# Token tiles and the first key/value pieces first, and sums of squares by columns of the transposed tokens

## The edit

The DMA order becomes: the token tiles with the first key and value piece, query pieces between the later tiles, conv pieces after them, and of the token-major rows only the core's own 128 (for the residual). The first pair's keys and values are accumulated as the tiles arrive; the first quarter of both pieces and the first tile come in parts of their own. The core's own columns are scaled out of the token tiles by GpSimd. ScalarE squares each tile, VectorE adds the squares over the tiles, TensorE sums them over the partitions (`token_sums`), and the roots of all tokens are taken in two GpSimd instructions and spread in three groups. Query, conv and the first pair's scores and scan come after that; the taps on VectorE and GpSimd start later, and the first scores are no longer among the second pair's steps.

```diff
-            if p == 1:
-                steps = {
-                    ("k", 0): [("z", 0), ("vt", 0, 0), ("vt", 0, 1)],
-                    ("k", 1): [("vt", 0, 2), ("split", 4)],
-                    ("k", 2): [("wt", 0, 0), ("wt", 0, 1)],
-                    ("v", 0): [("av", 0, 0), ("av", 0, 1), ("wt", 0, 2), ("wt", 0, 3)],
-                    ("v", 1): [("split", 5), ("av", 0, 2), ("wt", 0, 4), ("z", 1)],
-                    ("v", 2): [("av", 0, 3), ("av", 0, 4)],
-                }[kind, g]
...
             steps = steps_after(*unit)
             if kind == "k":
 
-                steps.insert(1 if steps[0][0] == "z" else 0, ("keys", p, g))
+                steps.insert(0, ("keys", p, g))
...
         def unit_bank(i):
-            return (5, 6, 0, 1, 2, 3, 4)[i] if i <= FIRST else (i - FIRST - 1) % 2
+            return (5, 6, 0, 1, 2, 3)[i] if i < FIRST else (i - FIRST) % 2
+
+        CONV_BANKS = (0, 1, 5, 6)
...
-        RB_GROUPS = [(0, 2), (2, 6), (6, XT)]
+        RB_GROUPS = [(0, 4), (4, 8), (8, XT)]
...
-            def load_x(t):
-                r = tile_rows(t)
-                if t == 0:
-                    sp.dma_start(h[:, :], window[0:P, :]).then_inc(x_loaded[2], 16)
-                    return
-                if t >= 3:
-                    sp.wait_ge(x_sumsq, t - 1)
-                sp.dma_start(xn_ring[0:r, (t - 1) % 2, :], window[t * P:t * P + r, :]).then_inc(x_loaded[(t - 1) % 2], 16)
-
             def load_xt(k):
                 if k >= XR:
-                    sp.wait_ge(xt_lo, k - XR + 1)
+                    sp.wait_ge(xt_lo, xt_count(k - XR))
+                    sp.wait_ge(squared, k - XR + 1)
+                    sp.wait_ge(own_scaled, k - XR + 1)
                 sp.dma_start(xt_raw[:, k % XR, :], window_t[:, k, :]).then_inc(xt_loaded[k % XR], 16)
...
-            def load_own(q):
-                ks = slice(q * KD // QUARTERS, (q + 1) * KD // QUARTERS)
-                sp.dma_start(x_own_t[:, ks, :], window_t[:, ks, 0:OWN]).then_inc(own_loaded[q], 16)
-
-            def load_first(q):
-                cols = slice(q * PIECE // QUARTERS, (q + 1) * PIECE // QUARTERS)
-                done = first_loaded[q] if q < QUARTERS - 1 else loaded(0)[0]
-                sp.dma_start(raw_of(0)[:, cols], weights[0][:, cols]).then_inc(done, 16)
+            def load_head(n):
+                sp.dma_start(raw_of(n)[:, 0:HEAD], weights[n][:, 0:HEAD]).then_inc(head_loaded[n], 16)
+
+            def load_tail(n):
+                sp.dma_start(raw_of(n)[:, HEAD:PIECE], weights[n][:, HEAD:PIECE]).then_inc(loaded(n)[0], 16)
 
             sp.dma_start(par[:, :], params).then_inc(par_loaded, 16)
-            for q in range(QUARTERS):
-                load_own(q)
-                load_first(q)
-            for n in range(1, 3):
+            load_head(0)
+            for g, (c0, n) in enumerate(GROUPS):
+                sp.dma_start(xt_raw[:, 0, c0:c0 + n], window_t[:, 0, c0:c0 + n]).then_inc(xt0_loaded[g], 16)
+                if g == 0:
+                    load_head(1)
+            load_xt(1)
+            load_tail(0)
+            load_tail(1)
+            load_xt(2)
+            load_xt(3)
+            for k in range(4, KD):
+                load_piece(k - 2)
+                load_xt(k)
+            for n in range(KD - 2, FIRST_PAIR + QC):
                 load_piece(n)
-            load_x(0)
-            for n in range(3, 5):
-                load_piece(n)
-            load_x(1)
-            for n in range(5, NR + 1):
-                load_piece(n)
-            load_xt(0)
-            for n in range(NR + 1, QC + 2):
-                load_piece(n)
-            load_xt(1)
-            for k in range(2, KD):
-                load_xt(k)
-                load_x(k)
-            load_x(KD)
-            for n in range(QC + 2, QC + SPLITS):
+            sp.dma_start(h[:, :], window[0:P, :]).then_inc(h_loaded, 16)
+            for n in range(FIRST_PAIR + QC, QC + SPLITS):
...
-            for t in range(XT):
-                r = tile_rows(t)
-                some_taps((0, 0, 1, 1, 1, 1, 1, 0, 0)[t])
-                pool.wait_ge(x_sumsq, t + 1)
-                inverse_root(sumsq[0:r, t:t + 1], 1.0 / D, r, t, root[0:r, t:t + 1], (x_var, 1), (x_root, t + 1))
+            pool.wait_ge(par_loaded, 16)
+            for k in range(KD):
+                pool.wait_ge(*xt_arrived(k, 0))
+                pool.tensor_scalar(x_own_t[:, k, :], xt_raw[:, k % XR, 0:OWN], g1[:, k:k + 1], None, ALU.mult).then_inc(own_scaled, 1)
+            pool.wait_ge(x_var, 2)
+            pool.tensor_tensor(root[:, 0:XT - 1], var[:, 0:XT - 1], half[:, :].to_broadcast([P, XT - 1]), ALU.pow).then_inc(x_root, 1)
+            r = tile_rows(XT - 1)
+            pool.tensor_tensor(root[0:r, XT - 1:XT], var[0:r, XT - 1:XT], half[0:r, :], ALU.pow).then_inc(x_root, 1)
...
-            POOL_TAPS_AT = (4, 4, 0, 0)
+            POOL_TAPS_AT = {(1, 0): 1, (1, 1): 1, (1, 2): 4, (2, 0): 1, (2, 1): 1, (2, 2): 3}
+            some_taps(2)
             for step in ORDER:
                 if step[0] == "keys":
                     keys_lo(*step[1:])
-                elif step[0] == "z":
-                    some_taps(POOL_TAPS_AT[step[1]])
+                    some_taps(POOL_TAPS_AT.get(step[1:], 0))
...
-            def square(t):
-                r = tile_rows(t)
-                if t:
-                    act.wait_ge(x_loaded[(t - 1) % 2], 16 * ((t + 1) // 2))
-                    act.wait_ge(x_sumsq, t)
-                else:
-                    act.wait_ge(x_loaded[2], 16)
-                src = xn_ring[0:r, (t - 1) % 2, :] if t else h[:, :]
-                act.activation(junk[0:r, :], src, ACT.Square, accum_out=sumsq[0:r, t:t + 1]).then_inc(x_sumsq, 1)
+            def square(k):
+
+                if k == 0:
+                    act.activation(square_sum[:, :], xt_raw[:, 0, :], ACT.Square).then_inc(squared, 1)
+                    return
+                if k >= 3:
+                    act.wait_ge(summed, k - 2)
+                act.activation(squares[:, k % 2, :], xt_raw[:, k % XR, :], ACT.Square).then_inc(squared, 1)
...
+            act.wait_ge(par_loaded, 16)
+            first_part_hi(0, 0)
+            for g, (c0, n) in enumerate(GROUPS):
+                act.wait_ge(*xt_arrived(0, g))
+                act.activation(ht_hi[:, 0, c0:c0 + n], xt_raw[:, 0, c0:c0 + n], ACT.Copy, scale=g1[:, 0:1]).then_inc(xt_hi, 1)
+                if g == 0:
+                    first_part_hi(1, 0)
+            window_hi(1)
             square(0)
+            first_part_hi(0, 1)
+            first_part_hi(1, 1)
             square(1)
-            act.wait_ge(par_loaded, 16)
-            spread(0)
-            conv_gate(0)
-            conv_gate(1)
-            conv_gate(2)
-            window_hi(0)
-            conv_gate(3)
-            hi(0)
-            hi(1)
-            window_hi(1)
             for k in range(2, KD):
                 window_hi(k)
                 square(k)
-                if k == 2:
-                    act.wait_ge(q_scaled, 1)
-                    act.activation(q_hi[:, :, :], q_f[:, :, :], ACT.Copy).then_inc(q_hi_done, 1)
-            square(KD)
-            spread(1)
-            hi(2)
-            spread(2)
+            for group in range(len(RB_GROUPS)):
+                spread(group)
...
+            act.wait_ge(q_scaled, 1)
+            act.activation(q_hi[:, :, :], q_f[:, :, :], ACT.Copy).then_inc(q_hi_done, 1)
+            conv_gate(0)
+            gates_of(0)
+            conv_gate(1)
+            hi(2)
+            conv_gate(2)
             hi(3)
+            conv_gate(3)
...
-            for k in range(KD):
-                if k % (KD // QUARTERS) == 0:
-                    dve.wait_ge(own_loaded[k // (KD // QUARTERS)], 16)
-                dve.tensor_scalar(x_own_t[:, k, :], x_own_t[:, k, :], g1[:, k:k + 1], None, ALU.mult).then_inc(own_scaled, 1)
-            dve.wait_ge(consts, 4)
...
-            def token_root(t):
-
-                r = tile_rows(t)
-                dve.wait_ge(x_root, t + 1)
-                if t >= 2:
-                    dve.wait_ge(rb_used, t - 1)
-                dve.tensor_scalar(diag[0:r, t % 2, 0:r], ident[0:r, 0:r], root[0:r, t:t + 1], None, ALU.mult).then_inc(diag_done, 1)
...
             def conv_glu(c):
-                dve.wait_ge(qc_ready, 2 * c + 2)
+                dve.wait_ge(qc_ready, CH + 2 * c + 2)
                 if c == 0:
-                    dve.wait_ge(rb_done, 1)
-                dve.tensor_tensor(gate_in[:, c, :], ps[:, c, OWN:2 * OWN], rstd_b[:, 0:OWN], ALU.mult).then_inc(conv_scaled, 1)
-                dve.tensor_tensor(u[:, c, :], ps[:, c, 0:OWN], rstd_b[:, 0:OWN], ALU.mult).then_inc(u_scaled, 1)
+                    dve.wait_ge(sum_ready, 1)
+                b = CONV_BANKS[c]
+                dve.tensor_tensor(gate_in[:, c, :], ps[:, b, OWN:2 * OWN], rstd_b[:, 0:OWN], ALU.mult).then_inc(conv_scaled, 1)
```

(247 more changed lines are left out.)

17 lines of the change are left out of this document (9 added, 8 removed).

## What the kernel has to compute

```python
hn = rmsnorm(h, mix_norm_g)                       # h: 1040 x 1024
q, k, v, ca, cg = split(hn @ w_in)                # five parts of width 512
z = q @ k.T / 8                                   # per head, 64 wide
w = exp(log_sigmoid(z) + sums of log_sigmoid(-z) over the keys between)
attn = w @ v
u = ca * sigmoid(cg)                              # then 31 taps along the tokens, per channel
conv = silu(layernorm(taps(u) + b))
h = h + concat(attn, conv) @ w_out
hn = rmsnorm(h, ffn_norm_g)
h = h + (silu(hn @ w_gate) * (hn @ w_up)) @ w_down    # inner width 2816
out = rmsnorm(h, final_norm_g)[16:]
```

## Baseline

| what | value |
|---|---|
| median of 2 timed runs | 317.11 us (311.17 and 323.05) |
| profiled execution | 305.36 us |
| its span on the slowest core | 302.7 us (cores 298.4 to 302.7) |
| granted TensorE clock, by core | 0.975 to 0.997 |
| busy: TensorE, VectorE, ScalarE, GpSimd | 279.0, 219.5, 155.0, 85.4 us |
| moved by DMA | 59.85 MB, mean 198 GB/s |
| chain that ended last, by engine | PE 57%, DVE 16%, DMA 13%, POOL 5% |

### Its profile

How to read it: one execution, slowest core, us unless ns; L and a number is a source line. 1 busy time by engine, 2 the same in 40 slices (tenths; PEclk the granted TensorE clock), 3 DMA queues, 4 the chain that set the end, 5 groups by cost and what they waited for, 6 DMA issues and landing times.

```text
span 302.7 us, 4313 instructions; the slowest of 8 cores (298.4 to 302.7 us)
## 1 busy us (share of the span) xinstructions
PE 279.0 (92%) x1568; PEld 245.9 (81%) x1569; DVE 219.5 (73%) x308; ACT 155.0 (51%) x237; POOL 85.4 (28%) x82
## 2 busy tenths in 40 slices
PE   5899896889997999999999989998999999999972
PEld 2799895888997999999999967786888888888851
DVE  1104789988988997566453788568988998887924
ACT  1033477645324404250244477958777778876722
POOL 2010129848987602100220062991000000000001
PEclk9599999999799999999999999999999999999978
DMA  6999999799110020202020049999999999999901
GB/s 132 294 344 319 314 302 294 201 265 315 44 38 35 0 71 0 73 0 71 0 69 2 0 127 282 328 344 346 338 348 279 337 337 342 345 337 286 270 10 69
DMA packets 17668, 59.85 MB, mean 198 GB/s; under 512 B 1888, under 2 KB 3040, under 8 KB 17648
## 3 DMA queue, kind: packets, MB, share of 16 engines
q1 hardware_dynamic: 17648, 59.58, 62.6%
HBM read 59.05 MB, written 0.52 MB: 197 GB/s over the span
## 4 chain that ended last, share of the span: by engine, by line
PE 57%; DVE 16%; DMA 13%; POOL 5%; ACT 3%; issue 3%; SPq 1%; POOLq 0%; ACTq 0%; DVEq 0%
PE ps L987 18%; PE ps L1117 13%; PE ps L1139 8%; DMA raw_v<-weights 6%; PE ps L940 5%; DVE conv L715 4%; DMA xn_ring<-window 4%; PE ps L1042 4%; PE ps L1006 3%; DMA raw<-weights 3%; POOL late L469 3%; PE ps L1027 2%; DVE gates L801 2%; DVE early L721 2%; DVE ht_lo L725 2%
## 5 line engine op out<-in xcount | busy, mean ns | idle before, releaser
L987 PE MATMUL ps<-ht_hi,early 128*128 128x346 f32 (+1 forms) x288 | 73.4, 328 | 0.0
L987 PEld LDWEIGHTS ps<-ht_hi,early 128*128 128x128 f32 x288 | 50.8, 190 | 1.0 <-issue 0.6
L987 PE MATMUL ps<-ht_lo,early 128*128 128x346 f32 (+1 forms) x144 | 46.3, 322 | 0.0
L715 DVE SCALAR_TENSOR_TENSOR conv<-u,par,conv 128x128 f32<-128x128 f32 x68 | 33.1, 546 | 0.0
L940 PE MATMUL ps<-x_own_t,raw 128*128 128x158 f32 (+1 forms) x192 | 27.6, 308 | 3.4 <-DMA raw<-weights 3.4
L1117 PE MATMUL ps<-late,h_hi 128*128 128x512 f32 x96 | 30.7, 400 | 0.0
L940 PEld LDWEIGHTS ps<-x_own_t,raw 128*128 128x128 f32 x192 | 26.9, 205 | 4.3 <-DMA raw<-weights 4.3
L721 DVE TENSOR_TENSOR early<-raw,early 128x1024 fp32r<-128x1024 f32 x19 | 26.1, 1393 | 5.4 <-ACT early L524 5.4
L987 PEld LDWEIGHTS ps<-ht_lo,early 128*128 128x128 f32 x144 | 27.4, 190 | 0.0
L721 DVE TENSOR_TENSOR late<-raw,late 128x1024 fp32r<-128x1024 f32 x20 | 23.9, 1221 | 3.2 <-ACT late L524 3.0
L494 POOL TENSOR_SCALAR var<-sumsq 128x1 f32<-128x1 f32 x1 | 0.2, 193 | 91.2 <-ACT junk L663 91.2
(11 more groups left out here) (146 smaller groups left out, 588.9 us busy)
## 6 DMA issues: line engine op xcount, KB each, us to landing
raw<-weights SPq DMA_DIRECT2D x55, 512.0 KB, 11.6
raw_v<-weights SPq DMA_DIRECT2D x13, 512.0 KB, 17.1
raw_w<-weights SPq DMA_DIRECT2D x9, 512.0 KB, 18.2
xt_raw<-window_t SPq DMA_DIRECT2D x8, 520.0 KB, 11.3
raw_floor<-weights SPq DMA_DIRECT2D x8, 512.0 KB, 18.2
xn_ring<-window SPq DMA_DIRECT2D x7, 512.0 KB, 7.7
raw_q<-weights SPq DMA_DIRECT2D x4, 512.0 KB, 17.9
raw_u<-weights SPq DMA_DIRECT2D x4, 512.0 KB, 19.3
```

The source lines that it names most:

```text
L715: dve.scalar_tensor_tensor(out=conv[:, c, :], in0=u[:, c, i:i + P], scalar=conv_w[:, c, HALO - i:HALO - i + 1], in1=conv[:, c, :], op0=ALU ...
L987: last = pe.matmul(ps[:, unit_bank(i), 0:cols], w[s][:, k, :], ht[m][:, k, c0:c0 + cols], start=(k == 0 and s == m == 0), stop=(k == KD - ...
```

## Measured

Faster: a run takes 0.84% less time than it did.

The kernel after takes 0.9916 of the time of the kernel before, 95% interval 0.9894 to 0.9939: 300.4 to 302.2 us beside 303.3 to 304.3 us, 2.5 us less by the means of those runs. All ratios here leave out the slower executions, in which some cores show a lower granted clock; the two times known beforehand (311.17 and 323.05 us) are 2.6% and 6.5% above the fastest of the kernel before (303.32 us) and are left out too.

The account below looks back on a forecast made before the run. Up to about 110 us the prediction took TensorE with gaps as the bound; fewer VectorE stalls would gain 6 us, taken as 4, so 309 us for the kernel before became 305 us, range 297 to 314.

Parts of the forecast that it names:

- the front: Start of the kernel: first keys and values end at 34 us, sums through first scores near 69 us, next key piece near 71 us.
- The last token tile, put near 28 us: Front loads: about 7.4 MB arrive first, 1.63 MB of it by 10 us, the rest at 321 GB/s.
- all pieces had been put at 2.42 us: TensorE's work in the front: 12 query and conv pieces at 2.42 us each, 29 us, unchanged by the change.
- the second pair's six units with their steps: From near 71 us: some 37 us, so the third pair begins near 108 us, where the chain before has 109.92 us.
- fewer stalls by VectorE: TensorE's gaps up to about 110 us: with fewer VectorE stalls the gain is 6 us, taken as 4.
- 14.62 us wait for a token-major row: In the chain of waits up to about 110 us: named first among the sources of TensorE's gaps.
- the 11.6 us of DMA taken away: Loads in the front: 912 token-major rows of 4 KB, 3.7 MB, at 321 GB/s, no longer loaded.
- strongest way to the other side: Taps moved behind the first scan hold up evacuations and transposes; TensorE stalls some 8 us more, time 313 us; slower 0.13.
- Taking 309 us for the kernel before: Base of the whole-kernel forecast: 309 us, beside 305.36 us profiled and 311.17 us, the better timed.

## Looking back

### Why the prediction was right in the front and wrong in the sum

The main cause of the measured outcome: the change brought TensorE 5.1 us forward at the third head pair's scores (median of the cores 124.6 us, before 129.8), and then 1.9 us on every core, 3.4 on half of them, were lost at the layer norm of the convolution, because VectorE finished its taps at 138.1 us and not at 124.4 us (slowest cores). The kernel ended 0.84% earlier (ratio 0.9916, 0.9894 to 0.9939). With VectorE's last eight taps left out, wait and half clock were gone and the ratio was 0.9836 (0.9793 to 0.9878).

**Where the front would end: right, in part by luck.** The prediction had the first pair's keys and values end at 34 us, query, convolution and first scores at 69 us, and the next key piece start at 71 us. They were 36.0, 68.9 and 69.6 us. Two misses of 2 us cancel in the 69 us. The last token tile, put near 28 us by 7.4 MB at 321 GB/s, was there at 30.3 us; TensorE, which had waited 4.6 us in all for the splits of the first tiles, worked without a gap from 18.35 us. And what follows took 32.9 us, not some 35: all pieces had been put at 2.42 us, and a query piece took 1.78 us, one of the last six convolution pieces 2.19 us.

**What the gain at the third pair is: mis-sized.** The prediction gave the second pair's six units with their steps 37 us and so had the third pair begin at 108 us, 2 us ahead. They took 34.6 us (69.6 to 104.2 us), and the pair began 5.6 us ahead, slowest core against slowest core. The second pair began no earlier than before (69.64 us, before 69.53 us), but with the first pair's scores done; so TensorE had 3.4 us less to do up to the third pair, and it was idle 2.4 us less. The prediction put fewer stalls by VectorE at 6 us in all without saying which, and then took 4. The largest that shrank is the wait for the first split attention weights, from 2.1 to 0.6 us, because the first scan now stands in the front. With the first pair's scores and scan put back that wait was 2.0 us again, and the third pair's scores came 2.1 us later.

**What gives the gain: partly wrong.** The prediction opened with the 14.62 us wait for a token-major row and the 11.6 us of DMA taken away. With those rows left out of the kernel before, the third pair's scores came only 1.5 us earlier and the ratio was 0.9936 (0.9879 to 0.9993); the chain then goes by a token tile that lands at 38.2 us and by the splits, taps and diagonals on VectorE. And loaded again behind the last tile of the kernel after they cost nothing that the trace shows. With the first scan put back the kernel was still 2.2 us ahead at the third pair's scores (127.6 us, before 129.8 us), but at the end its ratio was 0.9977 (0.9937 to 1.0016). How these 2.2 us divide between the rows and the order of the loads was not isolated.

**The loss behind it: not seen.** The prediction's sum has no term for a wait behind the third pair's start. Its strongest way to the other side named taps that hold up evacuations and transposes, at a price of 8 us. The taps did become late, but they held up one thing, the transposes behind the join ahead of the layer norm, for 1.9 us. That TensorE, idle so long, would then run at half clock for some 3 us on half of the cores was not named at all. With idle matmuls put in that wait the clock stayed up on all eight cores. By the Trainium skill (TensorE: Matmul & The Clock Gate, Part 1: The HAM clock gate) TensorE has a clock of 1.2 or 2.4 GHz, set by how busy it was recently; the trace agrees, with a granted clock of 0.50 and 1.00 and nothing else held for long.

**The size of the whole: mis-sized at its base.** The forecast was 4 us less than 309 us. The measured gain is 2.5 us, and the kernel before takes 303.3 to 304.3 us in the runs that the ratio compares. The failed step is "Taking 309 us for the kernel before", some 5 us too much: it lies between the profiled 305.36 us and a time of 311.17 us that is above all of those runs. So the 305 us forecast for the kernel after lies above every one of those runs of either kernel; and beside the median of 317.11 us that stood on record, 305 us is a fall of 3.8% where 0.84% was measured. The prediction saw 2 us at the third pair and took 4 for the whole; measured were 5.1 us at that pair's scores, and 2.5 us at the end. That the 4 comes near the 2.5 is luck: a lead taken too small stands against a loss left out.

### What to carry to other kernels

When work is moved later to let the critical engine start earlier, look for the next join that needs it: here the taps had slack before and none after, and the join took back more than a third of the lead on every core and two thirds on half of them. The longest wait in the chain is not what its removal is worth; the next pacer, read from the waits behind it, sets that. Compare two kernels at fixed points of the same engine's work, on all cores: intervals of 33.2, 35.1 and 36.6 us told three causes apart where whole times could not.

### What the runs showed of the hardware

- Behind the same wait of 1.9 us the granted clock fell to half on four of eight cores in three traces (the kernel after twice, and with the rows loaded again), not always the same ones; where it fell, the next unit of 24 products took 5.3 to 5.6 us, else 4.1. With the first scan put back it fell on two of the three cores that waited 1.9 us and on none of the five that waited 1.3 us.
- One tap product of GpSimd took 1.18 us shortly ahead of VectorE's scan (127.4 to 131.9 us) and 5.41 us beside it (start us, us; kernel after):

```profile
124.70 1.18 POOL L450 TENSOR_TENSOR tap_product<-u,par 128x512 f32<-128x512 f32 x1
...
127.40 5.41 POOL L450 TENSOR_TENSOR tap_product<-u,par 128x512 f32<-128x512 f32 x1
```

  The Trainium skill (GPSIMD Engine Reference, 1. Specifications) says that GpSimd shares its SBUF interfaces with VectorE and contends with VectorE's instructions of two SBUF inputs; the scan has two, and the trace agrees.
- VectorE's taps stretched as well: four of them took 3.01 us beside GpSimd's tap work (which ended at 134.2 us) and 1.14 us with GpSimd idle, just ahead of the join. How much of the late taps comes from that was not isolated.

```profile
131.82 3.01 DVE L713 SCALAR_TENSOR_TENSOR conv<-u,par,conv 128x128 f32<-128x128 f32 x4
...
136.93 1.14 DVE L713 SCALAR_TENSOR_TENSOR conv<-u,par,conv 128x128 f32<-128x128 f32 x4
```
